# A float32 residual copy for the gather, four pieces beside the ring, and a compressed softmax inside the recurrence

## The diff under test

The residual after the output projection is copied by chunks once, in float32 (`X2C`), instead of as a high and a low fp32r half; `disp` is float32, and the gather does one float32 product where it did two fp32r ones. The freed space holds two more pieces beside the ring; they are loaded between the pieces of the output projection. The scores and the softmax of the compressed branch move from behind the recurrence into its places 23 to 30. The turning of the recurrence's output goes token block by token block. At the start the first piece of w_in is loaded between the two token blocks, and its split comes earlier.

```diff
 
-        XSH = over("xs_hi", proj_at + 4 * T * D, T * D).rearrange("p (t c q) -> p t c q", t=T, c=KC)
-        XSL = over("xs_lo", xt_at, T * D).rearrange("p (t c q) -> p t c q", t=T, c=KC)
+        X2C = proj[:, T * D:2 * T * D].rearrange("p (t c q) -> p t c q", t=T, c=KC)
+        AHEAD_PIECES = 4
...
-        ahead = [nc.alloc_sbuf_tensor_at(f"ahead{u}", [P, PIECE], F32, offset=ahead_at + 4 * PIECE * u)[:, :]
-                 for u in range(2)]
+        ahead = [nc.alloc_sbuf_tensor_at(f"ahead{u}", [P, PIECE], F32, offset=at)[:, :]
+                 for u, at in enumerate((xt_at, xt_at + 4 * PIECE, ahead_at, ahead_at + 4 * PIECE))]
...
-        disp = over("disp", scr_at + 4 * 6144, T * QUAD * SLOTS).rearrange("p (t s) -> p t s", t=T)
+        disp = scr[:, 6144:6144 + T * QUAD * SLOTS].rearrange("p (t s) -> p t s", t=T)
...
-            return isinstance(pair, int) and pair == 0 and EP <= k < EP + 2
+            return isinstance(pair, int) and pair == 0 and EP <= k < EP + AHEAD_PIECES
...
                 (15, "qr", (0, 0)), (16, "qr", (0, 1)), (16, "qr", (1, 0)), (17, "qr", (1, 1)),
-                (19, "hid", 0), (20, "hid", 1), (21, "w2", 0), (22, "kr", (1, 0)), (23, "kr", (1, 1)),
-                (24, "kr", (0, 0)), (25, "kr", (0, 1)), (27, "w2", 1)]
+                (19, "hid", 0), (20, "hid", 1), (21, "w2", 0), (22, "kr", (1, 0)), (23, "sc", 0), (24, "kr", (1, 1)),
+                (25, "kr", (0, 0)), (26, "kr", (0, 1)), (30, "pc", 0), (32, "w2", 1)]
         SIDE_FIRST = sum(1 for p, _, _ in SIDE if p < len(STEPS) + 1)
...
-            for tau in range(T):
-                sp.dma_start(XN[:, tau, :], x_v[:, tau, :]).then_inc(x_loaded[tau], 16)
+            sp.dma_start(XN[:, 0, :], x_v[:, 0, :]).then_inc(x_loaded[0], 16)
+            sp.dma_start(slot(0, NCH), win_v[:, 0:4, ORDER[0] * NCH:(ORDER[0] + 1) * NCH]).then_inc(slot_loaded[0], 16)
+            sp.dma_start(XN[:, 1, :], x_v[:, 1, :]).then_inc(x_loaded[1], 16)
 
...
-                for i in range(PP):
+                for i in range(0 if q else 1, PP):
...
-                if k == 4:
+                if k == 3:
+                    sp.wait_ge(xl_ready, 4)
+                    first_pair_piece(EP)
+                elif k == 4:
+                    sp.wait_ge(xl_ready, 8)
+                    first_pair_piece(EP + 1)
...
                     if is_ahead(k, pair):
-                        sp.wait_ge(rstd_ready, 1)
-                        first_pair_piece(k)
-                        if k == EP + 1:
-                            for u in range(2):
+                        if k >= EP + 2:
+                            sp.wait_ge(rstd_ready, 1)
+                            first_pair_piece(k)
+                        if k == EP + AHEAD_PIECES - 1:
+                            for u in range(AHEAD_PIECES):
                                 sp.wait_ge(piece_used, MOE_PIECE + u + 1)
-                                sp.dma_start(expert_slot(u, 1), gate_v[2 + u, :, 0:PIECE]).then_inc(slot_loaded[u], 16)
+                                sp.dma_start(expert_slot(u, 1), (gate_v, up_v)[u // 2][2 + u % 2, :, 0:PIECE]
+                                             ).then_inc(slot_loaded[u], 16)
                         continue
-                    elif isinstance(pair, int) and pair == 1 and k < 2:
+                    elif isinstance(pair, int) and pair == 1 and k < AHEAD_PIECES:
                         continue
                     else:
...
+                elif kind == "sc":
+                    pe.wait_ge(side_saved, side_of("w2", 0) + 1)
+                    for tau in range(T):
+                        for a in range(NH // 2):
+                            o = b[:, tau * 256 + a * 32:tau * 256 + a * 32 + 32].rearrange("p (z n) -> p z n", z=2)
+                            g = a // 2
+                            last = pe.matmul(o[:, :, 0:NCMP], qUT[:, a, tau * P:(tau + 1) * P],
+                                             kcz[:, :, g * NCMP:(g + 1) * NCMP], start=True, stop=True)
+                elif kind == "pc":
+                    pe.wait_ge(pc_ready, 1)
+                    for tau in range(T):
+                        for o in range(2):
+                            last = pe.transpose(b[:, (2 * tau + o) * 128:(2 * tau + o + 1) * 128],
+                                                sc[:, tau, 8 * o:8 * o + 8, :].rearrange("p h n -> p (h n)"), ident)
                 elif which == 0:
...
-            pe.wait_ge(pc_ready, 1)
-            for tau in range(T):
-                for o in range(2):
-                    last = pe.transpose(bank[7][:, (2 * tau + o) * 128:(2 * tau + o + 1) * 128],
-                                        sc[:, tau, 8 * o:8 * o + 8, :].rearrange("p h n -> p (h n)"), ident)
-            last.then_inc(pcT_done, 1)
-            pe.wait_ge(pcT_ready, 1)
...
-            pe.wait_ge(hg_final, 2)
-            turn_pe(pe, 8, PJ[:, :, 0:HG], [bank[6], bank[7]])
+            for k in range(4):
+                tau, cg = divmod(k, 2)
+                pe.wait_ge(hg_final, tau + 1)
+                if k >= 2:
+                    pe.wait_ge(turned_used, 8 + k - 1)
+                for j in range(4):
+                    c = 4 * cg + j
+                    last = pe.transpose(bank[6 + k % 2][:, j * 128:(j + 1) * 128], PJ[:, tau, c:c + 127 * 8 + 1:8], ident)
+                last.then_inc(turned, 1)
...
-            def gather_one(c, tau, half, banks):
-                return pe.matmul(banks[c % 4][:, 0:QUAD * SLOTS], half[:, tau, c, :], disp[:, tau, :],
-                                 start=tau == 0 and half is XSH, stop=tau == T - 1 and half is XSL)
+            def gather_one(c, tau, banks):
+                return pe.matmul(banks[c % 4][:, 0:QUAD * SLOTS], X2C[:, tau, c, :], disp[:, tau, :],
+                                 start=tau == 0, stop=tau == T - 1)
...
-                if n == 5:
-                    split_act(act, 0)
-            for n in range(1, 3):
-                split_act(act, n)
+                if n in (1, 3):
+                    split_act(act, n // 2)
+            split_act(act, 2)
...
+                if place == 26:
+                    act.wait_ge(sc_in, 1)
+                    act.activation(sc, sc, ACT.Exp).then_inc(sc_exp, 1)
...
+                elif kind == "sc":
+                    act.wait_ge(cmp_zeroed, 1)
+                    pairs.append((sc[:, :, :, 0:NCMP], b[:, :].rearrange("p (t h n) -> p t h n", t=T, h=NH)[:, :, :, 0:NCMP]))
+                elif kind == "pc":
+                    pairs.append((pcT.rearrange("p t o q -> p (t o q)"), b[:, :]))
...
-            exponentials(0)
-            exponentials(1)
-            act.wait_ge(pcT_done, 1)
-            act.activation(pcT.rearrange("p t o q -> p (t o q)"), bank[7][:, :], ACT.Copy).then_inc(pcT_ready, 1)
             for tau in range(T):
                 for o in range(2):
                     act.wait_ge(oc_done, 2 * tau + o + 1)
                     act.activation(YN[:, tau, 512 * o:512 * o + 512], bank[4 + o][:, :], ACT.Copy).then_inc(oc_used, 1)
+            exponentials(0)
+            exponentials(1)
             split_y_act(act, 0)
...
-                    act.activation(XSH[:, tau, :, by_chunks(ch)], X2[:, tau, c].rearrange("p (q c) -> p c q", c=KC),
+                    act.activation(X2C[:, tau, :, by_chunks(ch)], X2[:, tau, c].rearrange("p (q c) -> p c q", c=KC),
...
-            turn_dve(dve, 0, D, 0, 0, front, range(6))
+            turn_dve(dve, 0, D, 0, 0, bank, range(4))
+            split_dve(dve, 0)
+            turn_dve(dve, 0, D, 0, 0, bank, range(4, 6))
             rest_of_x(4)
-            turn_dve(dve, 0, D, 0, 0, front, range(6, 8))
+            split_dve(dve, 1)
+            rest_of_x(5)
+            turn_dve(dve, 0, D, 0, 0, bank, range(6, 8))
+            rest_of_x(6)
+            rest_of_x(7)
...
+            def compressed_scores():
+
+                dve.wait_ge(side_saved, side_of("sc", 0) + 1)
+                dve.wait_ge(k_roped, 4)
+                for tau in range(T):
+                    s_ = sc[:, tau, :, 0:NCMP]
+                    run(dve.tensor_tensor(s_, s_, cm[:, tau, 0:NCMP].unsqueeze(1).to_broadcast([P, NH, NCMP]), ALU.mult))
+                    run(dve.tensor_tensor(s_, s_, cn[:, tau, 0:NCMP].unsqueeze(1).to_broadcast([P, NH, NCMP]), ALU.add))
+                run(dve.tensor_reduce(mx, sc[:, :, :, 0:NCMP], AX, ALU.max))
+                for tau in range(T):
+                    ins = dve.tensor_tensor(sc[:, tau, :, 0:NCMP], sc[:, tau, :, 0:NCMP],
+                                            mx[:, tau, :].unsqueeze(2).to_broadcast([P, NH, NCMP]), ALU.subtract)
+                    if tau:
+                        ins.then_inc(sc_in, 1)
+                    else:
+                        run(ins)
+
+            def compressed_softmax(part):
+
+                if part == 0:
+                    dve.wait_ge(sc_exp, 1)
+                    for tau in range(T):
```

(85 more changed lines are left out.)

## The program it belongs to

```python
h = rmsnorm(x, attn_norm[l]);  proj = h @ w_in[l]              # 256 tokens, D = 2048
y_hg  = hgrn2_mixer(...)                                       # gated linear recurrence, 8 heads
y_nsa = rmsnorm(nsa_mixer(...), nsa_out_norm[l])               # 16 query heads, 4 key groups, head size 64
# in nsa_mixer, the compressed branch:
s_c = einsum('bgrqd,bcgd->bgrqc', qr, kc) * scale              # 15 compressed tokens
p_c = softmax(where(m_c, s_c, NEG)) * m_c;  o_c = p_c @ v_c
x = x + concatenate([y_hg, y_nsa]) @ w_out[l]
x = x + hier_moe(rmsnorm(x, ffn_norm[l]), ...)                 # 32 experts of width 512, top 2 of one group
return rmsnorm(x, final_norm)
```

## Where the time went without the edit

| | |
|---|---|
| median of 3 runs | 1560.14 us (1559.65 to 1560.31) |
| profiled execution, its own time | 1559.11 us |
| span of its trace | 1557.3 us |
| TensorE busy (PE) | 1415.1 us, 91% |
| DVE busy / ACT busy | 533.5 us, 34% / 383.3 us, 25% |
| DMA | 489.61 MB, mean 314 GB/s |
| TensorE busy and DMA share in 200 to 390 us | 177.84 of 190 us, 0.41 |
| the same in 390 to 430 us | 28.64 of 40 us, 0.14 |
| first product of the input projection (L815) | starts at 17.82 us |
| gather (L1211) begins | 601.89 us |
| gate and up products L1233, output product L1289 | 470.0 us, 207.9 us busy |
| DMA share in 510 to 520, in 540 to 550, in 605 to 610 us | 0.00, 0.96, 0.07 |

### Its profile

One profiled execution on the slowest core, in us unless ns is written; L12 is line 12 of the kernel. 1 busy time (PEld: TensorE's weight loads), 2 busy tenths in 40 slices (PEclk: granted clock), 3 DMA queues, 4 the chain that ended last, 5 costly groups with the idle time before them and its releaser, 6 DMA issues.

```text
span 1557.3 us, 17721 instructions
## 1 busy us (share of the span) xinstructions
PE 1415.1 (91%) x6912; PEld 818.5 (53%) x6920; DVE 533.5 (34%) x808; ACT 383.3 (25%) x599; POOL 39.1 (3%) x58
## 2 busy tenths in 40 slices
PE   6999999988799997999999899889889889889886
PEld 5788888867578774344344234235235334334332
DVE  5854464275676754112012012012012112121105
ACT  5554544345354441101001001001001101001003
POOL 2000000030010000000000000000000000000000
PEclk9999999999799998999999999999999999999999
DMA  9555555511112477999999999999999999999997
GB/s 304 174 189 190 193 198 199 194 45 67 55 55 85 127 271 307 386 421 421 421 421 421 421 422 422 421 423 422 421 423 422 421 423 422 421 423 422 419 418 266
DMA packets 101563, 489.61 MB, mean 314 GB/s; under 512 B 8416, under 2 KB 12720, under 8 KB 52608
## 3 DMA queue, kind: packets, MB, share of 16 engines
q1 hardware_dynamic: 100560, 484.75, 78.0%
q0 software_dynamic: 944, 4.07, 0.9%
HBM read 486.70 MB, written 2.10 MB: 314 GB/s over the span
## 4 chain that ended last, share of the span: by engine, by line
PE 59%; DMA 31%; DVE 5%; issue 2%; ACT 2%; SPq 0%; DVEq 0%; ACTq 0%
DMA ring<-in_moe_w_up 28%; PE bank L1233 14%; PE bank L815 8%; PE bank L1289 8%; PE bank L816 8%; PE bank L817 8%; PE bank L1211 4%; DMA ring<-in_moe_w_down 2%; PE bank L994 2%; PE bank L1115 1%; PE bank L1271 1%; PE bank L1040 1%; PE bank L1329 1%; DVE w_lo L329 1%; PE bank L946 1%
## 5 line engine op out<-in xcount | busy, mean ns | idle before, releaser
L1233 PE MATMUL bank<-ring,xg 128*64 128x512 f32 x2032 | 470.0, 597 | 33.4 <-DMA ring<-in_moe_w_up 17.5
L1233 PEld LDWEIGHTS bank<-ring,xg 128*64 128x64 f32 x2032 | 156.0, 137 | 322.5 <-issue 253.5
L1289 PE MATMUL bank<-ring,scr 128*64 128x512 f32 x896 | 207.9, 609 | 26.5 <-ACT scr L1646 14.4
L815 PE MATMUL bank<-w_hi,x_hi 128*128 128x512 f32 x416 | 162.9, 392 | 5.1 <-DVE w_lo L329 5.1
L816 PE MATMUL bank<-w_hi,x_lo 128*128 128x512 f32 x416 | 162.4, 390 | 0.0
L817 PE MATMUL bank<-w_lo,x_hi 128*128 128x512 f32 x416 | 162.3, 390 | 0.0
L329 DVE TENSOR_TENSOR w_lo<-ring,w_hi 128x2048 fp32r<-128x2048 f32 x52 | 118.9, 2290 | 126.2 <-ACT w_hi L323 126.2
L1289 PEld LDWEIGHTS bank<-ring,scr 128*64 128x64 f32 x896 | 67.5, 139 | 141.5 <-issue 137.0
L2180 DVE TENSOR_TENSOR proj<-proj,bank 128x512 f32<-128x512 f32 x120 | 73.0, 680 | 189.4 <-PE bank L1271 189.4
L323 ACT ACTIVATE w_hi<-ring 128x2048 fp32r<-128x2048 f32 x52 | 99.3, 1914 | 137.7 <-PE bank L817 123.0
L2166 DVE SCALAR_TENSOR_TENSOR out_lo<-bank,scr,out_hi 128x512 fp32r<-128x512 f32 x64 | 43.9, 744 | 164.7 <-ACT out_hi L1651 159.4
(11 more groups left out here) (298 smaller groups left out, 1433.5 us busy)
## 6 DMA issues: line engine op xcount, KB each, us to landing
ring<-in_moe_w_up SPq DMA_DIRECT2D x128, 1024.0 KB, 22.8
ring<-in_moe_w_down SPq DMA_DIRECT2D x128, 1024.0 KB, 22.2
ring<-in_moe_w_gate SPq DMA_DIRECT2D x126, 1024.0 KB, 22.4
ring<-in_w_in SPq DMA_DIRECT2D x52, 1024.0 KB, 4.8
ring<-in_w_out SPq DMA_DIRECT2D x16, 1024.0 KB, 5.9
scr<-in_x SPq DMA_DIRECT2D x2, 1024.0 KB, 6.5
ring<-in_cmp_w_k SPq DMA_DIRECT2D x2, 1024.0 KB, 5.1
ring<-in_cmp_w_v SPq DMA_DIRECT2D x2, 1024.0 KB, 5.2
```

The lines of the kernel that those rows point to most:

```text
L815: pe.matmul(acc, xh, w_hi, start=start, stop=False)
L1233: last = pe.matmul(bank[w][64 * u:64 * u + 64, :], xg[:, c, (2 * i + u) * SLOTS:(2 * i + u + 1) * SLOTS], expert_slot(pos, of)[:, cc * NCH ...
L1289: last = pe.matmul(bank[2 + n][64 * u:64 * u + 64, :], hT[:, c, 64 * u:64 * u + 64], expert_slot(k, pair)[:, n * NCH:(n + 1) * NCH], start ...
```

## Expected

Bounds: a serial chain around nearly full TensorE up to the output projection, then the experts' load at DMA speed. 1560 - 12 + 4 - 1 - 1 + 2.5 + 5.5 = 1558, likeliest 1557 us; 1548 to 1567 us for 8 times in 10.

## On the chip

Slower: a run takes 0.58% more time than it did.

The changed kernel takes 1568.82 us in the median of 5 runs (1568.49 to 1569.12), against 1560.14 us before (5 runs, 1558.79 to 1562.64). The ratio is 1.0058, with a 95% interval of 1.0047 to 1.0068: slower by 8.7 us, where 1557 us was forecast. The profiled execution took 1569.12 us, its trace spans 1567.3 us (1557.3 us before).

What follows compares the result with a forecast made beforehand.

Steps and rivals of the forecast that it cites:

- The softmax behind the recurrence: Behind the recurrence: with compressed scores and softmax gone, its output is taken up near 414 us instead of 426.3, 12 us less.
- Inside the recurrence: In the recurrence: the moved scores and softmax add some 2.5 us to TensorE and some waits, 4 us back.
- The start: At the kernel's start: about 1 us gained, since the first product still waits for a block of the second tokens.
- the low half: Residual after the output projection: no longer making its low half gains another 1 us.
- The load put in front of the output projection's: Before the output projection: 1 MB ahead of loads the chain already waits for costs one piece, 2.5 us.
- The pieces beside the ring: Experts' stage: two more pieces bring almost nothing, since only 12 slots are refilled and their lead is gone once used.
- The float32 gather: Experts' stage: each quad grows by 4.6 us; the first two gathers show at the end less slack, 5 to 6 us.
- The strongest way to a slower time: Experts' stage: float32 gather keeps TensorE behind the loads for several quads, 4.6 us each; little of 12 us survives: 1568 us.

## Looking back

### Why the prediction was wrong

It foresaw a gain of 3 us, as the sum of six terms, with 1557 us as the likeliest time; the time rose by 8.7 us. The main cause of the rise is the float32 gather of the first quad, about 6 us: with that gather alone turned back into two fp32r products the kernel took 1562.75 us instead of 1568.82 us. The second is the place of the two new loads, 5 to 6 us: loaded behind the output projection's own they leave 1563.25 us. Against both stands what the softmax, the start and the turning bring together, 2.5 us: with them alone the kernel took 1556.99 us, ratio 0.9984.

The gather had been counted nearly at its size. The miss lies above all in that last part, where 9 us had been counted and 2.5 us came, and in the loads, where 2.5 us had been counted.

- **The softmax behind the recurrence was worth 12 us.** Right where it was taken away: from the last products of the recurrence to the first turning (transpose on TensorE) of its output the chain took 26.1 us before and 13.2 us after (407.48 to 420.65 us), 12.9 us less.
- **Inside the recurrence it would cost 4 us back.** Here the prediction failed first. The recurrence ends 7.3 us later. In the chain of the changed kernel VectorE's steps on the scores stand one behind the other from 384.43 us, and TensorE's next product starts only at 388.54 us, after 3.0 us of idle time; TensorE's score products and turnings come on top. With the steps left out, in a kernel with only this part of the change, the recurrence ended 4.6 us earlier. VectorE was busy 101.8 of the 190 us from 200 to 390 us in the kernel before, which by its share is room; but the recurrence's products wait for VectorE again and again, so in that order of work its steps were on the path.
- **TensorE's clock, a term the prediction did not have.** Of the lead of 5.6 us at the turning, 2.0 us go before the attention's steady part: 16.5 us of chain (420.65 to 437.14 us) where it was 14.5 us. From 424 to 428 us the granted clock was 0.52, and a float32 score product of 256 columns held the chain for 0.85 us (425.54 us), where the same form takes 0.43 us at a clock of 1.00 (437.69 us). The kernel before had a clock of 1.00 from 424 us on; its low stretch lay earlier, 0.50 to 0.53 from 416 to 424 us, where its products with the compressed values took 5.63 us, against 3.69 us in the changed kernel: 1.9 of the 26.1 us above. No run changed the clock alone, so its part in the 2.0 us is read from such rows only. Of the 3.6 us left in the attention, 0.5 us was left at its end, where TensorE ran at half its clock again. The part of the change without gather and new pieces lost 1.6 us in the same place.
- **The start would give 1 us, the low half 1 us.** The first product of the input projection starts at 17.99 us, against 17.82 us: nothing there. Dropping the low half is worth some 1 us, by two single traces: the gather starts at 598.79 us without it and at 599.80 us with it.
- **The load put in front of the output projection's would cost 2.5 us.** The mechanism was right and the size too small: it counted one piece of 1 MB where there are two. The runs give 5 to 6 us; the wait for the output projection's load, 13.1 us, is 3.9 to 4.2 us shorter in the two kernels without new pieces ahead of it, and what makes up the rest is not shown; in the single traces 0.8 to 1.8 us of it were there before the new pieces go out, with a clock at 520 to 526 us of 0.72 against 0.50. The idle stretch at 510 to 520 us could not be used: the queue issues in order, and its loads of the output projection waited for their slots, one of them 26.7 us for TensorE. Behind them the first new piece went out at 532.54 us, the second at 539.23 us. The Trainium skill, "DMA: Bandwidth & Descriptors", section "Queues, rings and completion order", says that each DMA engine consumes the descriptors of a ring in order. The trace agrees: the new pieces landed at 543.5 and 548.6 us, and the output projection's load issued at 544.36 us, behind both, only at 557.5 us; with the new pieces issued behind it, it took 9.2 us where it took 13.1 us.
- **The pieces beside the ring would bring almost nothing, since only 12 slots are refilled.** Right. Of the experts' loads the 29th is the one that refills the slot of the first piece of down weights and so waits for the first down product; before it the queue had fallen silent. With two or four pieces beside the ring it goes out 52.3 to 52.6 us after the start of the gather.
- **The float32 gather would cost 5 to 6 us, as the first two gathers come out at the end.** Nearly the right size, by luck: two errors cancel. A float32 product of 256 columns takes 0.48 us (1.93 us for four), not 0.43 us; so a quad grows by 6.2 us, not 4.6 us. And only the first gather counts: it stands before the 29th load and moves it from 45.7 to 52.3 us behind the start of the gather, 6.6 us (1.9 us in its first eight products, part of them at half clock in both kernels, and six times 0.78 us behind them). From the 29th load on, DMA runs at 422 GB/s nearly to the end, and no later gather shows: that stretch took 909.7 us before and 909.6 us after.

The strongest way to a slower time that had been named gave 1568 us; the number fits, and half of the mechanism. That little of the 12 us survives came true. But it had TensorE behind the loads for several quads, and seven float32 gathers cost nothing, with TensorE busy 379 of 400 us. The Trainium skill, "Perfetto Trace Analysis", section "Identifying the Most-Contended Engine", says that matmul busy time is a poor measure of how near TensorE is to its limit. This case is in line with it: TensorE's busy time grew by 43 us, and of the eight gathers behind most of that only the first moved the time.

### What to carry to other kernels

Where a stage runs at DMA speed, find the load at which the queue last falls silent, and what frees its slot. Only what stands before it counts; here it is one gather of eight, and pieces beside a ring which is refilled slot by slot do not move it. A transfer that is only a prefetch is paid for when it is queued ahead of one that the chain waits for; an idle stretch helps only if the queue can issue in it. And an engine's idle share gives no room for serial steps where another engine's work is waiting for it in turn.

### What the runs showed of the hardware

The granted clock of TensorE fell at the end of the attention in all six kernels traced that have the softmax inside the recurrence (to between 0.50 and 0.72 over 6 us), and not in the one before. Busy time by stretch of the changed kernel:

```profile
514.00:520.00 6.00, 3.85 (x32) 3.43 (x32) 4.89 (x12) 2.40 (x2) 0.00 (x0) 1.00 0.00 0
520.00:526.00 6.00, 6.00 (x22) 5.32 (x22) 3.03 (x3) 2.15 (x4) 0.00 (x0) 0.50 0.01 3
```

The kernel before:

```profile
514.00:520.00 6.00, 5.18 (x35) 4.52 (x34) 5.79 (x11) 1.93 (x8) 0.00 (x0) 1.00 0.00 0
520.00:526.00 6.00, 4.68 (x36) 4.22 (x35) 3.29 (x9) 2.40 (x2) 0.00 (x0) 1.00 0.01 3
```

The last 16 products of the attention, from 519.56 us and so nearly all at 0.50 of full speed, the lower level of 1.2 GHz, took 3.24 us; the same ones took 1.98 us at 2.4 GHz. Ahead of the fall TensorE was busy 3.85 of 6 us. But the kernel before has the same products with the same gaps between them only 3.7 us later, and kept its clock. What decided it stays open; no run moved the stretch in time alone.

From the 29th load to the end, seven kernels with TensorE busy between 1415 and 1458 us agree within 1 us (909.6 to 910.6 us).
